# First feature's projections moved into the norm, its weights loaded earlier, index scores beside the second feature, norm weights as rows

### What does this kernel compute?

```python
h = rms_norm(x, norm_w)                      # y * rsqrt(mean(y*y) + eps) * norm_w
p = h @ w_in
(qa, ka, va, za, qi, ki, wi, qb, kb, vb, zb, bb, ab, ga, gb) = split_columns(p)
# index score of the attention branch, then the 256 best causal keys of each query
rel = relu(einsum('bqhd,bsd->bqhs', qi_b, k_idx))
score = einsum('bqhs,bqh->bqs', rel, wi_b) * idx_scale
# delta branch: causal convolution, silu, l2 norm, decay, then the chunked delta rule
qkv = silu(causal_depthwise_conv(concat(qb, kb, vb), conv_w))
g = -exp(a_log) * softplus(ab + dt_bias)
m = sigmoid(ga) * ya + sigmoid(gb) * yb
out = x + m @ w_out
```

### Which lines change?

The norm weights are loaded as 128 equal rows and multiplied in with the scale, ahead of the transposes. ScalarE and VectorE then take the high and the low part straight from the transposes' banks; GpSimd makes no low parts. The weights of the first feature are loaded ahead of the own ones, and its spans stand between the small fills, with four fills inside the norm, the first of them after the sixth tile's transposes. The query fills follow the small ones; the decay block and the scores move from the first feature to the second, and VectorE reads the decay block ahead of its sums of scores.

```diff
@@ -132,7 +132,7 @@
 
 LATE_OWN = 4
 TILE_ORDER = [NT - 1] + list(range(NT - 1))
-X_RING, EARLY_FILLS = 6, 3
+X_RING, EARLY_FILLS = 6, 4
 
 
 def ready_at(a, b):
...
@@ -155,26 +154,24 @@
 
 
     ident = consts[:, 0:P]
-    xt, xn, junk, h, nwT = space.xt, space.xn, space.junk, space.h, space.nwT
+    xt, xn, junk, norm_rows = space.xt, space.xn, space.junk, space.norm_w
     ssq, mean, root, rstd = space.ssq, space.mean, space.root, space.rstd
     tr = [bank[:].rearrange("p (k i) -> p k i", k=4) for bank in banks[:4]]
     sem = lambda n: keep.enter_context(nc.semaphore(n))
 
     x_loaded = [sem(f"x_loaded{j}") for j in range(NT)]
     rows_of = lambda j: tile_rows(TILE_ORDER[j])
-    nw_loaded, consts_in, warm_ready, nw_turned, nw_ready = (
-        sem(n) for n in ("nw_loaded", "consts_in", "warm_ready", "nw_turned", "norm_w_ready"))
-    nw_rows, warm = space.nw_rows, space.warm
+    nw_loaded, consts_in, warm_ready, warm = sem("nw_loaded"), sem("consts_in"), sem("warm_ready"), space.warm
     squared, mean_ready, root_ready, rstd_ready = (
         sem(n) for n in ("squared", "mean_ready", "root_ready", "rstd_ready"))
-    scaled, turned, weighted = sem("scaled"), sem("turned"), normed.weighted
+    scaled, turned = sem("scaled"), sem("turned")
     high_ready, low_ready, own_ready = normed.high, normed.low, normed.own
 
     def place(m):
 
         t, g = TILE_ORDER[m // 2], m % 2
         c, n = tile_col(t), tile_rows(t)
-        return (slice(None), slice(4 * g, 4 * g + 4), slice(c, c + n)), h[:, m % 4, :, 0:n]
+        return (slice(None), slice(4 * g, 4 * g + 4), slice(c, c + n)), tr[m % 4][:, :, 0:n]
 
     def on_sync(sp):
         def load(j):
...
@@ -184,26 +181,22 @@
             sp.dma_start(xt[:n, j % X_RING], x_hist[c:c + n]).then_inc(x_loaded[j], 16)
 
         load(0)
+        sp.dma_start(norm_rows[:], norm_w.to_broadcast([P, D])).then_inc(nw_loaded, 16)
         sp.dma_start(consts[:, 0:P], const_tab[:, 0:P]).then_inc(consts_in, 16)
         load(1)
-        sp.dma_start(nw_rows[:], norm_w.rearrange("l (k p) -> (l k) p", p=P)).then_inc(nw_loaded, 16)
         for j in range(2, 5):
             load(j)
         weights.load_feature(sp, 0)
         for j in range(5, NT):
             load(j)
+        weights.load_feature(sp, 1)
         weights.load_own(sp, 0)
         sp.dma_start(consts[:, P:], const_tab[:, P:]).then_inc(normed.consts, 16)
         weights.load_own(sp, 1)
-        weights.load_feature(sp, 1)
         weights.load_feature(sp, 2)
 
     def on_gpsimd(pool):
         nc.gpsimd.memset(warm[:], 1.0).then_inc(warm_ready, 1)
-        for m in range(2 * NT):
-            at, src = place(m)
-            pool.wait_ge(high_ready, m + 1)
-            nc.gpsimd.tensor_tensor(h_low[at], src, h_high[at], ALU.subtract).then_inc(low_ready, 1)
 
     def on_scalar(act):
         def square(t):
...
@@ -232,7 +225,7 @@
             if t >= 1:
                 for m in (2 * t - 2, 2 * t - 1):
                     at, src = place(m)
-                    act.wait_ge(weighted, m + 1)
+                    act.wait_ge(turned, m + 1)
                     if TILE_ORDER[m // 2] == NT - 2:
                         nc.scalar.activation(h_own[:, 4 * (m % 2):4 * (m % 2) + 4, 0:HALO], src[:, :, P - HALO:P],
                                              ACT.Copy).then_inc(own_ready, 1)
...
@@ -244,10 +237,10 @@
                 act.wait_ge(weights.loaded[0], 32)
                 raw_w, high, _ = weights.split_of(0)
                 nc.scalar.activation(high, raw_w, ACT.Copy).then_inc(weights.high_ready, 1)
-            if t == 8:
+            if t == 7:
                 early_fills.scalar(act, 0)
-        early_fills.scalar(act, 1)
-        early_fills.scalar(act, 2)
+        for n in range(1, EARLY_FILLS):
+            early_fills.scalar(act, n)
 
     def on_vector(dve):
         def average(t):
...
@@ -263,31 +256,22 @@
 
         average(0)
         invert(0)
+        dve.wait_ge(nw_loaded, 16)
         for t in range(NT + 1):
             if t < NT:
                 n = rows_of(t)
                 dve.wait_ge(rstd_ready, t + 1)
                 if t >= 2:
                     dve.wait_ge(turned, 2 * (t - 1))
-                nc.vector.tensor_scalar(xn[:n, t % 2], xt[:n, t % X_RING], rstd[:n, t:t + 1], None,
-                                        ALU.mult).then_inc(scaled, 1)
+                nc.vector.scalar_tensor_tensor(xn[:n, t % 2], xt[:n, t % X_RING], rstd[:n, t:t + 1], norm_rows[:n],
+                                               ALU.mult, ALU.mult).then_inc(scaled, 1)
             if t == 0:
-                dve.wait_ge(nw_turned, 1)
-                nc.vector.tensor_copy(nwT[:], tr[3][:, 0, 0:KD]).then_inc(nw_ready, 1)
                 average(1)
-            if t == 1:
-                dve.wait_ge(nw_ready, 1)
             if t >= 1:
-                n = rows_of(t - 1)
-                for g in range(2):
-                    m = 2 * (t - 1) + g
-                    dve.wait_ge(turned, m + 1)
-                    if m >= 4:
-                        dve.wait_ge(low_ready, m - 3)
-                    nc.vector.tensor_tensor(
-                        h[:, m % 4, :, 0:n], tr[m % 4][:, :, 0:n],
-                        nwT[:, 4 * g:4 * g + 4].unsqueeze(2).to_broadcast([P, 4, n]),
-                        ALU.mult).then_inc(weighted, 1)
+                for m in (2 * t - 2, 2 * t - 1):
+                    at, src = place(m)
+                    dve.wait_ge(high_ready, m + 1)
+                    nc.vector.tensor_tensor(h_low[at], src, h_high[at], ALU.subtract).then_inc(low_ready, 1)
             if t + 1 < NT:
                 invert(t + 1)
             if t + 2 < NT:
...
@@ -299,25 +283,21 @@
 
     def on_tensor(pe):
         pe.wait_ge(consts_in, 16)
-        pe.wait_ge(nw_loaded, 16)
-        nc.tensor.transpose(tr[3][:, 0, 0:KD], nw_rows[:], ident[0:KD, 0:KD]).then_inc(nw_turned, 1)
         for t in range(NT):
             n = rows_of(t)
             pe.wait_ge(scaled, t + 1)
-            if t == 1:
-                pe.wait_ge(nw_ready, 1)
             for g in range(2):
                 if 2 * t + g >= 4:
-                    pe.wait_ge(weighted, 2 * t + g - 3)
+                    pe.wait_ge(low_ready, 2 * t + g - 3)
                 for k in range(4):
                     f = (4 * g + k) * P
                     last = nc.tensor.transpose(tr[(2 * t + g) % 4][:, k, 0:n], xn[:n, t % 2, f:f + P],
                                                ident[:n, :n])
                 last.then_inc(turned, 1)
-            if t == 6:
-                early_fills.tensor(pe, 0)
-        early_fills.tensor(pe, 1)
-        early_fills.tensor(pe, 2)
+            if t in (5, 6):
+                early_fills.tensor(pe, t - 5)
+        for n in range(2, EARLY_FILLS):
+            early_fills.tensor(pe, n)
     return Programs(on_sync, on_gpsimd, on_tensor, on_scalar, on_vector)
 
 
...
@@ -339,15 +319,14 @@
         self.slots = len(self.features)
         self.late = self.own[-LATE_OWN:]
         self.in_slots = len(self.own) - LATE_OWN
-        fills = [("small", 0), ("qi", 0), ("qi", 1), ("small", 1), ("qi", 2), ("qi", 3), ("small", 2), ("cw",), ("small_turned",)]
+        fills = [("small", 0), ("k", 0, 0), ("small", 1), ("k", 0, 1), ("small", 2), ("cw",), ("k", 0, 2), ("small_turned",)]
+        fills += [("qi", f) for f in range(KA)]
         rel = [("rel", 2 * p + i, s) for p in range(H // 2) for s in range(len(spans(T))) for i in range(2)]
         self.own_of = {}
         at = 2
         for n, (what, f, _) in enumerate(self.features):
-            for i in range(len(spans(T))):
-                fills += [(what, f, i)] + (rel[H * i:H * i + H] if n == 0 else [])
-            if n == 0:
-                fills += [("decay",)]
+            for i in range(len(spans(T)) if n else 0):
+                fills += [(what, f, i)] + ([("decay",)] if n == 1 and i == 0 else []) + (rel[12 * i:12 * i + 12] if n == 1 else [])
             if 2 <= n <= H + 1:
                 fills += [("kk", n - 2, g) for g in range(3)]
             upto = 2 + -(-(self.in_slots - 2) * (n + 1) // self.slots)
...
@@ -549,7 +527,7 @@
 
         sp.dma_start(alog[:], a_log.to_broadcast([P, H])).then_inc(vectors_loaded, 16)
         sp.dma_start(dtb[:], dt_bias.to_broadcast([P, H])).then_inc(vectors_loaded, 16)
-        sp.wait_ge(normed.weighted, 2 * NT)
+        sp.wait_ge(normed.low, 2 * NT)
         sp.dma_start(cw_rows, conv_w[0].rearrange("k (f p) -> (k f) p", p=P)).then_inc(cw_loaded, 16)
 
         load_feature(3)
...
@@ -613,12 +591,12 @@
             nc.gpsimd.affine_select(out=here_E, in_=here_E, compare_op=ALU.is_gt, fill=HIDDEN, base=0,
                                     pattern=[[0, NT], [1, P]], channel_multiplier=-1).then_inc(masked, 1)
 
-        pool.wait_ge(normed.high, 2 * NT)
+        pool.wait_ge(w_low_ready, 1)
+        split(1)
         pool.wait_ge(normed.low, 2 * NT)
```

(17 more changed lines are left out.)

### What does the profiler show before the change?

How to read it: one execution, slowest core, us unless ns; L and a number is a source line. 1 busy time by engine, 2 the same in 40 slices (tenths; PEclk the granted TensorE clock), 3 DMA queues, 4 the chain that set the end, 5 groups by cost and what they waited for, 6 DMA issues and landing times.

```text
span 632.5 us, 11223 instructions; the slowest of 8 cores (624.9 to 632.5 us)
## 1 busy us (share of the span) xinstructions
PE 595.6 (94%) x4471; PEld 539.3 (85%) x4471; DVE 443.9 (70%) x702; ACT 295.1 (47%) x627; POOL 157.0 (25%) x113
## 2 busy tenths in 40 slices
PE   3698999999999999999999999998879999989997
PEld 2597899999999999999999999987667787988643
DVE  3922469988985999988999999554378657555510
ACT  6636544666866741124223421245564845662600
POOL 2772209444442222224233353000004000000000
PEclk9999999999999999999999999999999979999999
DMA  8955039566668546962552658896842334475910
GB/s 197 291 125 149 3 58 291 183 173 183 216 169 267 149 129 130 216 188 89 169 143 55 242 172 248 233 284 183 182 109 65 74 82 110 108 252 169 334 63 33
DMA packets 125782, 103.03 MB, mean 163 GB/s; under 512 B 25012, under 2 KB 114316, under 8 KB 125660
## 3 DMA queue, kind: packets, MB, share of 16 engines
q1 hardware_dynamic: 108468, 82.04, 48.0%
q10 hardware_dynamic: 17264, 20.29, 9.2%
HBM read 80.04 MB, written 22.00 MB: 161 GB/s over the span
## 4 chain that ended last, share of the span: by engine, by line
PE 85%; ACT 6%; DMA 4%; DVE 1%; issue 1%; SPq 1%; POOL 1%; ACTq 0%; DVEq 0%
PE bank L88 15%; PE bank L90 15%; PE bank L89 15%; PE bank L97 13%; PE bank L1902 4%; PE bank L1353 3%; PE bank L709 3%; PE bank L1395 2%; PE bank L1382 2%; PE bank L1317 2%; PE bank L1402 2%; PE bank L1481 2%; DMA xt<-in_x_hist 2%; DMA own_raw<-in_w_in 1%; PE bank L1442 1%
## 5 line engine op out<-in xcount | busy, mean ns | idle before, releaser
L88 PE MATMUL bank<-h_high,w_high 128*128 128x352 f32 (+3 forms) x600 | 196.6, 328 | 0.0
L90 PE MATMUL bank<-h_high,w_low 128*128 128x352 f32 (+3 forms) x600 | 193.0, 322 | 0.0
L89 PE MATMUL bank<-h_low,w_high 128*128 128x352 f32 (+3 forms) x600 | 192.7, 321 | 0.0
L88 PEld LDWEIGHTS bank<-h_high,w_high 128*128 128x128 f32 (+1 forms) x600 | 112.6, 188 | 1.5 <-ACT early_free L764 1.0
L89 PEld LDWEIGHTS bank<-h_low,w_high 128*128 128x128 f32 (+1 forms) x600 | 112.6, 188 | 0.5
L90 PEld LDWEIGHTS bank<-h_high,w_low 128*128 128x128 f32 (+1 forms) x600 | 112.3, 187 | 0.2
L925 DVE SCALAR_TENSOR_TENSOR early_free<-early_free,cw 128x1040 f32<-128x1040 f32 x48 | 87.8, 1830 | 11.5 <-ACT early_free L802 10.3
L764 ACT ACTIVATE early_free<-bank 128x352 f32<-128x352 f32 (+3 forms) x77 | 32.6, 450 | 113.9 <-PE bank L90 99.5
L602 POOL CAST w_high<-w_raw 128x1024 fp32r<-128x1024 f32 x24 | 27.7, 1152 | 176.6 <-PE bank L90 171.0
L604 POOL TENSOR_TENSOR w_low<-w_raw,w_high 128x1024 fp32r<-128x1024 f32 x24 | 62.2, 2592 | 2.0
L97 PE MATMUL bank<-own_raw,h_own 128*128 128x256 f32 x256 | 58.0, 380 | 1.0 <-DMA own_raw<-in_w_in 1.0
(11 more groups left out here) (232 smaller groups left out, 948.0 us busy)
## 6 DMA issues: line engine op xcount, KB each, us to landing
own_raw<-in_w_in SPq DMA_DIRECT2D x22, 1024.0 KB, 10.7
w_raw<-in_w_in SPq DMA_DIRECT2D x24, 512.0 KB, 8.6
y_dram<-early_free ACTq DMA_DIRECT2D x16, 576.0 KB, 4.0
branch_space<-y_dram SPq DMA_DIRECT2D x18, 512.0 KB, 6.5
early_free<-grow_dram SPq DMA_DIRECT2D x8, 576.0 KB, 6.5
U_dram<-early_free ACTq DMA_DIRECT2D x8, 576.0 KB, 4.5
xt<-in_x_hist SPq DMA_DIRECT2D x8, 512.0 KB, 7.6
branch_space<-U_dram SPq DMA_DIRECT2D x8, 512.0 KB, 8.1
```

The lines of the kernel that those rows point to most:

```text
L88: nc.tensor.matmul(out, w_high, x_high, start=(k == 0), stop=False)
L89: nc.tensor.matmul(out, w_high, x_low, start=False, stop=False)
L90: last = nc.tensor.matmul(out, w_low, x_high, start=False, stop=(k == len(ws) - 1))
```

### How fast was the old version?

| what | value |
|---|---|
| time, median of 2 runs | 661.57 us (658.03 to 665.1) |
| profiled execution | 634.01 us, span 632.5 us (cores 624.9 to 632.5) |
| busy TensorE, VectorE, ScalarE, GpSimd | 94%, 70%, 47%, 25% |
| TensorE busy, 42 to 47 us | 5.00 of 5.00 us |
| TensorE busy, 47 to 52, 52 to 57, 57 to 62 us | 4.05, 4.75, 4.17 of 5.00 us each |
| TensorE busy, 62 to 400 us | 338 of 338 us |
| TensorE busy, 400 to 500 us | 90.11 of 100 us |
| VectorE busy, 200 to 300 and 300 to 400 us | 86.64 and 97.79 of 100 us |
| transfer engines busy, 9 to 19 and 19 to 28 us | 0.98 (238 GB/s) and 0.97 (293 GB/s) |
| share of the chain that ended last | TensorE 85%, ScalarE 6%, transfers 4% |

### What was predicted before the run?

TensorE was taken to set the end; minus 1 (start), plus 1 (second small span), minus 2 (gaps) and plus 4 (scores) gave about 2 us longer, within the spread of runs: 661 us predicted, between 643 and 670 us.

### Faster or slower?

Run time went up by 2.4%.

The change made the kernel slower: the ratio to the kernel before is 1.0242 (95% interval 1.0189 to 1.0295), about 15 us. The forecast was 661 us and no change. The median is 652.01 us (11 runs) against 656.48 us for the kernel before (10 runs); the ratio, not these two medians, is the comparison, as some runs of the kernel before were disturbed up to 718.93 us, and its undisturbed ones lie at 634.27 to 637.37 us. The profiled execution took 648.81 us, with cores from 640.4 to 647.3 us (before 624.9 to 632.5 us).

A forecast was written before the change was run, and what follows sets the result against it.

The forecast's parts named there:

- TensorE sets the end, and only its start and its gaps count: TensorE is busy almost without a gap from 28.79 us to about 400 us; gains need an earlier start or closed gaps.
- The gaps between 47 and 62 us are closed, 2.0 us won: First feature's spans between small fills, query products ahead of scores: the wait for copied index keys is covered, 2.0 us won.
- the sum: Start minus 1, second small span plus 1, gaps minus 2, wait at the scores plus 4: about 2 us longer.
- Scores directly behind the decay block cost about 4 us: ScalarE's nine transfers, table load and exponentials delay emptying score banks; TensorE, with eight banks, stands still about 4 us.
- The price of a wait: TensorE's standstill before the scores, about 4 us, entered the forecast as plus 4 us, with no slower clock behind it.
- Products start at 27 to 28.5 us, a gain of about 1 us: TensorE's first products: some 2 us earlier without the slow multiplication, about 2.2 us lost to loading 512 KB of norm weights.
- the second span of the small products: Early TensorE products, said to wait on the eighth tile of x and lose about 1 us.
- the chances: Whole kernel: faster by over 2% 0.1, within 2% 0.82, slower by over 2% 0.08.

### Why was the prediction wrong?

The main cause of the outcome is the new order of the fills. It made TensorE wait twice, and lose its full clock behind the waits, just before the stage in which it has no slack. The first key product came at 116.9 us instead of 101.5 us (medians of the cores), 15.4 us late; with the first two query fills put back between the small ones and the decay block moved one span ahead of the scores it came at 106.8 us. That takes back 10.1 of the 15.4 us, and the kernel's ratio to the one before fell from 1.0242 (1.0189 to 1.0295) to 1.0037 (1.0007 to 1.0068).

- **"TensorE sets the end, and only its start and its gaps count": right.** From the first key product to the last product of three it was 303.6 us before, after, and in every run between. The 15.4 us lost ahead of it were still 14.5 us in the median span (643.6 against 629.1 us).

- **"The gaps between 47 and 62 us are closed, 2.0 us won": the gaps did close, but the same move opened a longer wait that the sum put at nothing. This is the step that failed.** What was taken for one wait, for the copied index keys, had been two, here on the slowest core of the kernel before:

```profile
52.00 0.71 PE L685 MATMUL bank<-consts,early_free 24*128 24x24 f32 x9 [0.95 <-ACT early_free L726]
57.83 2.61 PE L695 MATMUL bank<-early_free 64*128 64x352 f32 x16 [1.07 <-DMA early_free<-early_free]
```

The first, for ScalarE to empty the last small fill, was 0.95 us on all eight cores; the one for the keys was 0.3 to 1.1 us on five of them. Both went. What the prediction did not follow was who frees the buffers of the own weights, those of the core's own columns. There are two; the third block is loaded into the first, which the first two query fills must have read. These fills had run inside and just behind the norm, and the transfer was issued at 39.88 us. With all four put into one piece after the small fills it was issued at 65.52 us, and TensorE, done with the queries at 69.1 us, stood for 4.4 us on the slowest core, 2.6 to 4.9 us on the eight. With only those two fills put back, the first key product came 5.6 us earlier and the ratio fell to 1.0159 (1.0135 to 1.0184).

- **"Scores directly behind the decay block cost about 4 us": the wait itself was right.** TensorE stood 3.8 us on the slowest core (3.8 to 4.7 us on the eight), because ScalarE issued nine transfers for 3.27 us and loaded a table for 1.28 us before it emptied a score bank. With only the decay block moved ahead of that, the first key product came 9.1 us earlier and the ratio fell to 1.011 (1.008 to 1.014). That is more than the wait: TensorE was idle for 5.4 us less, as the wait for the own weights was shorter too (1.9 to 5.1 us), and busy for 3.9 us less, for the next reason.

- **The price of a wait was taken to be its length: too low.** After each of the two waits the granted clock of the slowest core fell from 1.00: to a mean of 0.61 between 72 and 80 us, and of 0.83 between 90 and 100 us, where in the kernel before it had been 1.00 throughout; its two levels are 1.2 and 2.4 GHz. The fill behind the first wait took 6.03 us on the slowest core; with no wait ahead of it the same fill took 3.62 us at the full clock. The Trainium skill, "TensorE: Matmul & The Clock Gate", Part 1, says of the gate that "the default state is throttled, and activity releases the throttle"; the trace agrees, with the 0.61 right behind the 4.4 us in which TensorE did nothing. The granted clock did not fall behind every wait, and the length of the wait alone did not decide: with the change it fell behind the first wait on seven cores (2.7 to 4.9 us) and not on the eighth (2.6 us), and with only the decay block moved on two (4.4 and 5.1 us) and not on six (1.9 to 2.9 us). With both waits closed it stayed at 1.00 from 36 to 120 us on all eight cores.

- **"Products start at 27 to 28.5 us, a gain of about 1 us": wrong in sign.** They started at 29.5 us, before at 28.1 us. The load of the norm weights as 128 rows was priced about right, at 2.2 us from its 512 KB: without it the first product came at 27.1 us, 2.4 us earlier. The term that was mis-sized is the gain: with the multiplication behind the transposes gone the products were to start 2 us earlier, and without the load that was 1.0 us. Also, 2 us won and 2.2 us lost are no gain of 1 us. At the end the load is worth little: the kernel as changed but without it took 649.1 us, 1.0209 (1.0187 to 1.0231) times the kernel before, since the wait for the own weights grew in its place (5.7 instead of 4.4 us on the slowest cores). Once both waits were closed, leaving out the load moved the first key product by 2.1 us, and the times did not tell the two apart.

- **The sum, the range and the chances.** Minus 1 for the start, plus 1 for the second span of the small products, minus 2 for the gaps and plus 4 for the scores gave 2 us. In the traces (medians of the cores) the four were plus 1.4, plus 0.8, minus 1.3 and plus 4.2, or 5.1 us. The sum had nothing for the wait for the own weights, 3.8 us, and for TensorE being busy for 6.0 us longer up to the first key product; with these it is 14.9 us, where 15.4 us were measured. Of the 6.0 us, 2.9 came back when both waits were closed (75.7 us busy). That 652.01 us lie inside the range of 643 to 670 us is luck: its base of 661.57 us lies some 25 us above the 637 us that 652.01 us and the ratio give for the kernel before. Slower by over 2% had been given a chance of 0.08.

What stays open: with both waits closed and the weights not loaded, the first key product is still 3.2 us later than before, though the products start 1.0 us earlier. From the first product up to it TensorE is busy for 75.6 us, where it was busy for 72.5 us (medians of the cores): about 1 us of this are eight transposes that now come behind the first product, and the 48 scores take 8.9 instead of 7.8 us. The rest was not taken apart.

### What carries over to other kernels?

When fills are reordered, follow each buffer that they read, not only the data that they write: the last reader of a buffer sets when the next load into it may start, and here a reader moved back by 26 us moved that load by 26 us (39.88 to 65.52 us). Price a wait of TensorE in a dense stage with the slower clock behind it, by rows at either level. When two waits are mended at once and the gains do not add, look in the trace for the wait that the mending itself made before doubting the theory.

### What was not expected of the hardware?

Loading one row of 4 KB into 128 partitions was slow. Here are the transfer engines' busy tenths and GB/s from 0 to 32 us, in 40 slices, of the kernel after, and then the GB/s of the kernel before:

```profile
DMA  0054991296969999899537989999999999999989
GB/s 0 0 56 189 410 241 5 41 179 72 122 211 338 317 389 399 330 305 209 74 29 67 164 200 251 338 348 358 389 374 222 193 231 293 319 298 287 296 288 279
```

```profile
GB/s 0 0 31 292 307 218 181 252 297 241 317 328 261 261 204 124 10 148 317 169 266 307 415 333 307 321 247 247 242 276 294 312 302 308 352 302 236 255 228 287
```

From 4.8 to 8.8 us the kernel after moved 5, 41, 179, 72 and 122 GB/s, the kernel before 181 to 317. ScalarE read the first tile of x, also 512 KB, from 5.07 us on, 4.3 us after its issue; the rows took 9.4 us, and the 64 KB tile of x issued behind them 9.2 us, in the kernel before 4.6 us (each on its slowest core). Whether it is the same row read 128 times, or eight cores reading it at once, was not separated.

The scale of a tile cost VectorE 1.28 us with the norm weights multiplied in, and 0.75 us without for the first tile in the kernel before (up to 1.88 us for later ones, while GpSimd was making low parts):

```profile
7.77 0.75 DVE L272 TENSOR_SCALAR xn<-xt,rstd 128x1024 f32<-128x1024 f32 x1
```

The Trainium skill, "VectorE: DVE Perf Modes", Mode 2×_2P, says that in fp32 an operation with one tensor can use both read ports and one with two tensors cannot. The trace agrees, with 0.75 against 1.28 us.
